# The sample's rows moved from the last to the first of five row blocks

**Profile.** One profiled execution on the slowest core, in us unless ns is written; L12 is line 12 of the kernel. 1 busy time (PEld: TensorE's weight loads), 2 busy tenths in 40 slices (PEclk: granted clock), 3 DMA queues, 4 the chain that ended last, 5 costly groups with the idle time before them and its releaser, 6 DMA issues.

```text
span 2093.1 us, 33530 instructions; the slowest of 8 cores (2059.1 to 2093.1 us)
## 1 busy us (share of the span) xinstructions
PE 1530.7 (73%) x13424; PEld 741.1 (35%) x13424; DVE 851.9 (41%) x1517; ACT 751.9 (36%) x1354; POOL 126.4 (6%) x168
## 2 busy tenths in 40 slices
PE   4645556776879958777799687787996666578955
PEld 1312452332345513333455233234552222344433
DVE  1426232244654332346544324565433254324322
ACT  3524232354533332536333325453332233320121
POOL 0211000000100010000000100000000111000000
PEclk9666556897989978879899789889997777688968
DMA  8996941389953233524231335242322759113376
GB/s 156 108 131 70 107 58 62 100 140 155 122 118 123 72 137 94 111 66 79 78 122 72 125 99 119 79 76 73 122 72 79 173 178 177 52 52 91 133 274 246
DMA packets 116356, 235.64 MB, mean 113 GB/s; under 512 B 29552, under 2 KB 89328, under 8 KB 104560
## 3 DMA queue, kind: packets, MB, share of 16 engines
q0 software_dynamic: 96336, 103.26, 31.0%
q1 hardware_dynamic: 19872, 130.26, 18.3%
HBM read 284.11 MB, written 40.57 MB: 155 GB/s over the span
## 4 chain that ended last, share of the span: by engine, by line
PE 54%; DMA 14%; DVE 13%; ACT 10%; issue 7%; POOL 1%; SPq 0%; DVEq 0%; ACTq 0%; POOLq 0%
PE ps L1017 11%; PE ps L1005 9%; PE ps L974 7%; DMA sb_xring<-w_in 6%; PE ps L696 3%; PE ps L583 3%; PE ps L985 3%; DMA wbf<-w_b_out 2%; PE ps L860 2%; DMA sb_yring<-wbf 1%; PE ps L784 1%; PE ps L772 1%; DMA sb_arx<-xp 1%; PE ps L849 1%; DVE sb_arx L1325 1%
## 5 line engine op out<-in xcount | busy, mean ns | idle before, releaser
L1005 PE MATMUL ps<-sb_hT,sb_yring 128*128 128x512 bf16 (+1 forms) x1280 | 269.2, 365 | 5.7 <-DMA sb_yring<-wbf 4.6
L1017 PE MATMUL ps<-sb_yring,sb_ary 128*128 128x512 bf16 (+1 forms) x1088 | 256.1, 382 | 11.3 <-DMA sb_yring<-wbf 10.5
L696 PE MATMUL ps<-sb_hT,sb_xring 128*128 128x512 bf16 (+1 forms) x560 | 137.2, 408 | 60.6 <-DMA sb_xring<-w_in 40.9
L974 PE MATMUL ps<-sb_hT,sb_yring 128*128 128x512 bf16 (+1 forms) x640 | 163.1, 411 | 19.9 <-DMA sb_yring<-wbf 9.3
L1615 DVE TENSOR_TENSOR sb_ary<-sb_ary 128x512 bf16<-128x512 f32 (+1 forms) x160 | 94.7, 596 | 192.1 <-ACT sb_ary L1294 191.5
L1588 DVE SCALAR_TENSOR_TENSOR sb_ary<-sb_ary,ps 128x512 f32<-128x512 f32 (+1 forms) x80 | 47.4, 593 | 294.9 <-PE ps L974 209.8
L1294 ACT ACTIVATE sb_ary<-ps 128x512 f32<-128x512 f32 (+1 forms) x160 | 82.4, 521 | 220.5 <-PE ps L1005 219.6
L1005 PEld LDWEIGHTS ps<-sb_hT,sb_yring 128*128 128x128 bf16 x1280 | 107.8, 105 | 130.3 <-issue 39.8
L1017 PEld LDWEIGHTS ps<-sb_yring,sb_ary 128*128 128x128 bf16 (+1 forms) x1088 | 99.7, 99 | 122.8 <-issue 19.3
L583 PE MATMUL ps<-sb_hT,sb_xring 128*128 128x512 bf16 (+1 forms) x480 | 94.4, 355 | 20.1 <-DMA sb_xring<-w_in 18.5
L974 PE MATMUL ps<-sb_oT,sb_yring 128*128 128x512 bf16 (+1 forms) x320 | 81.1, 383 | 35.8 <-ACT sb_ary L1272 35.8
(11 more groups left out here) (272 smaller groups left out, 2376.6 us busy)
## 6 DMA issues: line engine op xcount, KB each, us to landing
sb_yring<-wbf SPq DMA_DIRECT2D x90, 1024.0 KB, 6.1
sb_xring<-w_in POOLq DMA_DIRECT2D x35, 1024.0 KB, 11.4
sb_yring<-wbf SPq DMA_DIRECT2D x40, 768.0 KB, 5.8
wbf<-w_up POOLq DMA_DIRECT2D x8, 1024.0 KB, 19.4
wbf<-w_down POOLq DMA_DIRECT2D x8, 1024.0 KB, 22.5
sb_ary<-xp POOLq DMA_DIRECT2D x16, 512.0 KB, 9.6
y_p<-sb_ary POOLq DMA_DIRECT2D x16, 512.0 KB, 4.1
sb_arx<-xp POOLq DMA_DIRECT2D x12, 512.0 KB, 6.5
```

What stands on the lines that cost most here:

```text
L696: m = e.matmul(pst[i % 2][:, 0:w], W[:, k, c:c + 128], h[:, k, 0:w], start=k == 0, stop=k == 7)
L974: m = e.matmul(p, w(at, k), rhs, start=k == 0, stop=k == ng - 1)
L1005: m = e.matmul(p, wu[:, k, (fb % 4) * 128:(fb % 4 + 1) * 128], h[:, k, 0:n], start=k == 0, stop=k == 7)
L1017: m = e.matmul(p, Y.aT[:, k, i * 128:i * 128 + r], wd[k // 8][:, k % 8, :], start=k == 0, stop=k == 15)
```

**Starting point.**

| | before |
|---|---|
| median of 3 runs (lowest, highest) | 2101.62 us (2097.78, 2135.86) |
| the profiled execution, its span | 2094.68 us, 2093.1 us |
| spans of the eight cores | 2059.1 to 2093.1 us |
| granted TensorE clock, by core | 0.822 to 0.832 |
| PE, DVE, ACT busy | 73%, 41%, 36% of the span |
| chain that ended last | PE 54%, DMA 14%, DVE 13%, ACT 10%, issue 7% |
| `xring<-w_in` in that chain | 6% |
| rounding (`wbf<-w_b_out`) in that chain | 2% |

**Computes.**

```python
h = rmsnorm(x)                      # x: 2048 prompt rows or 64 sample rows per core, 1024 wide
u = h @ W_in                        # 1024 x 5888: HGRN2 q,f,i,g | RWKV-7 r,k,v,lora | two gates
o_a, S_a = hgrn2(u_a, S_a0)         # 4 heads, 128x128 state, chunks of 64 rows
o_b, S_b = rwkv7(u_b, u_b_prev, S_b0)   # 8 heads, 64x64 state
x = x + (sigmoid(g_a) * (o_a @ W_a) + sigmoid(g_b) * (o_b @ W_b)) @ W_out
x = x + relu(rmsnorm(x) @ W_up)**2 @ W_down      # 1024 -> 4096 -> 1024
y = rmsnorm(x)
```

**Patch.** The sample becomes block 0 and the prompt blocks 1 to 4. Period 0 is now the sample's branch part alone, period 1 the first prompt block's branch part beside the sample's dense part (0.5 dense step for each branch step), period 5 the last prompt block's dense part. `c0` is the number of a prompt block's first chunk. The sample's states move from GpSimd's queue to SyncE's, ahead of the first dense weights; their constants get one place at the end of `ary` and are loaded once. The roundings are dealt out anew: 4 and 8 in period 0 (6 and 10 before), 8 and 6 in period 1 (6 and 4 before).

```diff
-SAMPLE = 4
+SAMPLE, LAST = 0, 4
...
-ROUNDED_BEHIND = {(0, 5): 6, (0, NX): 10, (1, 5): 6, (1, 7): 4}
+ROUNDED_BEHIND = {(0, 5): 4, (0, NX): 8, (1, 5): 8, (1, 7): 6}
...
-GR = [Group(b, 512, [4 * b + i for i in range(4)], 128, 64, 8, 2, 5, False) for b in range(4)] + [Group(4, 64, [16], 64, 4, 16, 1, 1, True)]
+GR = [Group(0, 64, [16], 64, 4, 16, 1, 1, None, True)] + [Group(b + 1, 512, [4 * b + i for i in range(4)], 128, 64, 8, 2, 5, 8 * b, False) for b in range(4)]
...
-        credit += (room or 1.0) * DENSE_PER_PART
+        credit += (room or 1.0) * share
...
-DENSE_PER_PART = 0.75
+
+SAMPLE_SHARE, PROMPT_SHARE = 0.5, 0.75
...
+        csts = ary[:, YA - 1024:YA].bitcast(BF16)
...
-            if g.id == 3:
-                e.wait_ge(*on("o_wkp"))
+            if g.is_s:
+                for q in range(4):
+                    e.wait_ge(*on(f"o_wks{q}"))
 
...
         def sp(e):
+            e.dma_start(out=N.xin[0][0:64, :], in_=xs).then_inc(*land("first"))
+            e.dma_start(out=N.xin[1][0:16, :], in_=shs).then_inc(*land("xin_s"))
             e.dma_start(out=pv[:, 0:NPV], in_=pv_d).then_inc(*land("pv"))
-            for i in range(4):
-                e.dma_start(out=N.xin[i][:], in_=xp[i * 128:(i + 1) * 128, :]).then_inc(*land(f"first{i}"))
-                if i == 0:
-                    e.dma_start(out=pbc[:, PB_GMIX:PB_GMIX + D], in_=pb_d[:, PB_GMIX:PB_GMIX + D]).then_inc(*land("gmix"))
+            e.dma_start(out=pbc[:, PB_GMIX:PB_GMIX + D], in_=pb_d[:, PB_GMIX:PB_GMIX + D]).then_inc(*land("gmix"))
             e.dma_start(out=cstf[:], in_=cstf_d).then_inc(*land("cstf"))
             e.wait_ge(*on("gmix"))
             e.dma_start(out=pbc[:, PB_GMLP:NPB], in_=pb_d[:, PB_GMLP:NPB]).then_inc(*land("pbc"))
+            e.wait_ge(*on("hf", 16))
+            e.dma_start(out=sh_s, in_=N.hf[3:64:4, :]).then_inc(*land("o_shs"))
+            sp_hgrn_states(e)
+            sp_rwkv_states_in(e)
             for n in range(NBLK * NY):
                 b, p = divmod(n, NY)
...
+            e.dma_start(out=csts, in_=csts_d).then_inc(*land("csts"))
             rounding = iter(range(NY))
...
                         e.dma_start(out=sh_p, in_=N.hf[127:128, :]).then_inc(*land("o_shp"))
-                    if g.is_s:
-                        e.wait_ge(*on("hf", 16))
-                        e.dma_start(out=sh_s, in_=N.hf[3:64:4, :]).then_inc(*land("o_shs"))
                     for p in range(NX):
                         if p >= 2:
...
-                        if g.is_s and p == 3:
-                            pool_hgrn_states(e)
                     if b + 1 < NBLK:
                         pool_x(e, b + 1, 0)
                         pool_x(e, b + 1, 1)
                         for _ in range(ROUNDED_BEHIND.get((b, NX), 0)):
                             pool_round(e, next(rounding))
-                    if b == 3:
+                    if b == LAST:
                         e.wait_ge(*on("Sh", 31))
                         e.dma_start(out=hg_p.rearrange("h k v -> k h v"), in_=Sh[:]).then_inc(*land("o_hgp"))
...
-                e.wait_ge(*on("o_y0", g.id))
-
-        def pool_hgrn_states(e):
+            if g.id == LAST:
+                for i in range(len(g.tiles)):
+                    e.wait_ge(*on(f"o_y{i}", g.id))
+
+        def sp_hgrn_states(e):
             B = HB[SAMPLE]
             after_norm(e, GR[SAMPLE])
-            e.dma_start(out=B.csts, in_=csts_d).then_inc(*land("csts_h"))
             for j in range(4):
                 if j >= 2:
                     e.wait_ge(*on(f"o_hgs{j % 2}", j - 2))
                 e.dma_start(out=B.s0f[j % 2], in_=shg[:, j, :, :].rearrange("b k v -> k b v")).then_inc(*land(f"s0f{j % 2}", j))
                 if j >= 1:
-                    pool_hgrn_state_out(e, j - 1)
-            pool_hgrn_state_out(e, 3)
-
-        def pool_hgrn_state_out(e, j):
+                    sp_hgrn_state_out(e, j - 1)
+            sp_hgrn_state_out(e, 3)
+
+        def sp_hgrn_state_out(e, j):
             e.wait_ge(*on("hst_dve.s0", j))
             e.dma_start(out=hg_s[:, j, :, :].rearrange("b k v -> k b v"), in_=HB[SAMPLE].s0f[j % 2]).then_inc(*land(f"o_hgs{j % 2}", *([j] if j < 2 else [])))
 
-        def pool_rwkv_states(e):
+        def sp_rwkv_states_in(e):
             B = RB[SAMPLE]
             after_hgrn(e, GR[SAMPLE])
-            e.dma_start(out=B.csts, in_=csts_d).then_inc(*land("csts_r"))
             e.dma_start(out=B.esel[0:64, :], in_=esel_d).then_inc(*land("esel"))
             for q in range(4):
                 e.dma_start(out=B.s0n[q], in_=swk[:, 2 * q:2 * q + 2, :, :].rearrange("b h i k -> (h i) b k")).then_inc(*land(f"s0n{q}"))
+
+        def sp_rwkv_states_out(e):
+            B = RB[SAMPLE]
...
-                run_period(pe_branch(e, GR[b]) if b < NBLK else (), pe_dense(e, GR[b - 1]) if b else iter(()))
+                run_period(pe_branch(e, GR[b]) if b < NBLK else (), pe_dense(e, GR[b - 1]) if b else iter(()), SAMPLE_SHARE if b == 1 else PROMPT_SHARE)
```

More of the change, by code:

```diff
@@ L141 @@
     pass
-Group = collections.namedtuple("Group", "id n tiles rows csz nch nci nlev is_s")
-GR = [Group(b, 512, [4 * b + i for i in range(4)], 128, 64, 8, 2, 5, False) for b in range(4)] + [Group(4, 64, [16], 64, 4, 16, 1, 1, True)]
+Group = collections.namedtuple("Group", "id n tiles rows csz nch nci nlev c0 is_s")
+GR = [Group(0, 64, [16], 64, 4, 16, 1, 1, None, True)] + [Group(b + 1, 512, [4 * b + i for i in range(4)], 128, 64, 8, 2, 5, 8 * b, False) for b in range(4)]
 def together(*gens):
@@ L159, in together, with run_period @@
             yield 1.4
-def run_period(branch, dense):
+def run_period(branch, dense, share):
     credit = 0.0
     for room in branch:
-        credit += (room or 1.0) * DENSE_PER_PART
+        credit += (room or 1.0) * share
         while credit >= 1.0:
@@ L277, in hgrn_buffers @@
                 B.s0f, B.s0b, B.vbd = [v16(A.f32(2048)) for _ in range(2)], v16(A.bf(2048)), v16(A.bf(2048))
-                B.csts = A.bf(2048)
+                B.csts = csts
             return B
-        HB = [hgrn_buffers(512, False)] * 4 + [hgrn_buffers(64, True)]
+        HB = [hgrn_buffers(64, True)] + [hgrn_buffers(512, False)] * 4
         def rwkv_buffers(n, is_s):
@@ L291, in rwkv_buffers @@
             if is_s:
-                B.csts, B.esel = A.bf(2048), A.f32(1024)
+                B.csts, B.esel = csts, A.f32(1024)
                 B.s0n = [v16(A.f32(1024)) for _ in range(4)]
@@ L323, in rwkv_buffers @@
             return B
-        RB = [rwkv_buffers(512, False)] * 4 + [rwkv_buffers(64, True)]
+        RB = [rwkv_buffers(64, True)] + [rwkv_buffers(512, False)] * 4
         Y = SimpleBuffers()
@@ L421, in sp @@
             e.dma_start(out=pbc[:, PB_GMLP:NPB], in_=pb_d[:, PB_GMLP:NPB]).then_inc(*land("pbc"))
+            e.wait_ge(*on("hf", 16))
+            e.dma_start(out=sh_s, in_=N.hf[3:64:4, :]).then_inc(*land("o_shs"))
+            sp_hgrn_states(e)
+            sp_rwkv_states_in(e)
             for n in range(NBLK * NY):
                 b, p = divmod(n, NY)
+                if n == YSLOTS:
+                    sp_rwkv_states_out(e)
                 if n >= YSLOTS:
@@ L471, in pool @@
                         e.wait_ge(*on("wkp_sb"))
-                        e.dma_start(out=wk_p.rearrange("h i k -> i h k"), in_=RB[0].ysq[0][0:64, :].rearrange("p (h k) -> p h k", h=8)).then_inc(*land("o_wkp"))
-                    if g.is_s:
-                        pool_rwkv_states(e)
+                        e.dma_start(out=wk_p.rearrange("h i k -> i h k"), in_=RB[LAST].ysq[0][0:64, :].rearrange("p (h k) -> p h k", h=8)).then_inc(*land("o_wkp"))
                 else:
@@ L502, in pool_norm_in @@
                 e.dma_start(out=N.xin[i][0:g.rows, :], in_=src).then_inc(*land(f"xin{i}", g.id))
-            if g.is_s:
-                e.dma_start(out=N.xin[1][0:16, :], in_=shs).then_inc(*land("xin_s"))
         def pool_res_in(e, g):
@@ L617, in pe_hgrn @@
                         if i:
-                            e.wait_ge(*on("hs_dve.St", 8 * b + 2 * i - 2 + ci))
+                            e.wait_ge(*on("hs_dve.St", g.c0 + 2 * i - 2 + ci))
                         for j in range(4):
                             m = e.matmul(ps[:, j, :], B.kt_tm[i][rs, j * 128:(j + 1) * 128], B.v_tm[i][rs, j * 128:(j + 1) * 128], start=True, stop=True)
-                        m.then_inc(*inc("su_mm", 8 * b + 2 * i + ci))
+                        m.then_inc(*inc("su_mm", g.c0 + 2 * i + ci))
                 yield
@@ L632, in pe_hgrn @@
                     for ci in range(2):
-                        c = 8 * b + 2 * i + ci
+                        c = g.c0 + 2 * i + ci
                         if c:
@@ L668, in pe_hgrn @@
             if not g.is_s:
-                e.wait_ge(*on("hs_dve.St", 8 * b + 7))
+                e.wait_ge(*on("hs_dve.St", g.c0 + 7))
             else:
@@ L798, in pe_chain @@
             for ci in range(2):
-                n = 8 * b + 2 * i + ci
```

(25 more changed lines are left out.)

**Effect.** Slower: a run takes 1.4% more time than it did.

The changed kernel takes 2124.97 us (median of 3 runs, 2124.78 to 2132.69); before it was 2101.62. The ratio is 1.0139 with an interval of 1.0108 to 1.017: 1.4% slower, some 29 us. The profiled execution spans 2123.3 us; its cores span 2097.1 to 2123.3 us at clocks of 0.810 to 0.871.

What follows compares the result with a forecast made beforehand. The sample's long branch chain of small steps loses its cover as its dense part gains one, nearly cancelling: 285 + 370 + 1260 + 206 = 2121 us. Predicted 2118 us, range 2065 to 2170.

Steps and rivals of the forecast that it cites:

- The sample's branches alone: Period 0: a chain of small steps, 319 us beside dense work before, put at 285 us alone.
- The last prompt block's dense part alone: End of the kernel: 768 matmuls make 166 us; norms between, final norm and store add an estimated 40; about 206 us.
- hide its weight stream: Period 1: the sample's dense part, 90 us alone at the end before, should hide its weight stream beside prompt branches.
- The first prompt block's period: Period 1: repeats the old period 0, less start-up, plus the sample's dense steps woven into a latency chain; 370 us.
- the start-up: Period 1: some 30 us of the old period 0 that would not recur when the first prompt block comes second.
- the woven dense steps: Period 1: the sample's dense steps, 44 us of PE, woven into the first prompt block's latency chain.
- The three full periods: Middle of the kernel: they keep their make-up at 420 us each, so 1260 us stay.
- The way to the other side: Start: sample's branches only 230 us, first prompt block's 335, kernel 2035 us; faster by over 2% given 0.12.

**Why the prediction was right.**

The outcome, 1.4% slower, is a difference of two large terms. (Old order: the sample last; new order: the sample first. Roundings: the copies that turn the dense weights to bf16 in HBM.) Moving the sample to the front leaves its branches alone at the start: they cost 185 us beside the last prompt block's dense part and cost 281 us alone, 96 lost. Its dense part, which took 90 us alone at the end, costs 34 beside the first prompt block's branches, 56 won. The rest of the profile moved by 10.

- The sample's branches alone, forecast at 285 us: 280.8. Right, and for the stated reasons. It was 319 us beside dense work, less what the woven steps cost the chain, plus what the roundings cost it. In the old order, with the prompt's MLP steps kept out until the branches were done, the branches were 60 us shorter, at 259; in the new order, with 24 of the 26 roundings left out, they were 16 us shorter, at 264.8. That this is a chain of small steps is clearest in its RWKV-7 half: 146.3 us with the roundings, at a DMA share of 1.03, and 146.2 without them, at 0.47.
- The last prompt block's dense part alone, forecast at 206 us: 203, of which 27.6 us for each group of 128 MLP matmuls, as read before.
- The sample's dense part was to hide its weight stream beside prompt branches: mostly. It costs 34 us instead of 90. Held back after its first 16 steps until the branches were done, it cost 34 to 37 us more again, so this gain is shown in its larger part.
- The first prompt block's period, forecast at 370 us: 389.5, the one mis-sized term. It was built as 355, less 30 for the start-up, plus 44 for the woven dense steps. The start-up was not saved: its first branch matmul ran at 28.6 us when the block came first, and 24.5 us after the period's start when it came second, since norm and load of rows stand there in either case. That saved 4 and not 30. The rest, 389.5 less 351.5, is 38 for the woven steps, by subtraction. The roundings hardly enter: without them the two periods are 303.9 and 335.0 us, 31 apart in place of 34. The eight roundings ahead of the last two branch pieces did stall TensorE for longer than the six before (48.2 us for piece 6 against 22.8), but in the old order the roundings beside the RWKV-7 steps cost about as much again, in waits that name no engine (32 us of that period's chain, 3 without roundings).
- The three full periods, forecast at 1260 us: 1249.7. The error of 20 above and this one, with 4 and 3 of the other terms, cancel to 2 in the sum (2121 forecast, 2123.3 in the trace). The closeness to 2118 is partly luck.
- The way to the other side, branches in 230 us and the first prompt block's period in 335, would have needed more than the roundings gone: with them left out these were 265 and 335, and even then the new order was the slower one, 2056.9 us against 2045.2.

Where the lost 96 us are: the cover of the prompt's MLP was worth 25 us. In the old order, with only these steps held back until the sample's branches were done, the kernel ran 1.2% slower (interval 0.7% to 1.7%): 78 us of dense work came into the open and the branches were only 60 us shorter. The roundings around the exposed branches are 16 us (280.8 us against 264.8), which fits the runs: the gap between the orders was 1.4% with roundings and 0.6% without. These two are shown by runs. The rest is read from traces alone. The projections of the last prompt block, 43.5 us for 192 matmuls, now run in the open; in the old order they ran inside the first half of the sample's branches, and could not be held back there, since the branches must wait for them. But that first half is no shorter without them: 118.6 us in the new order without roundings, 117 in the old order with the MLP held back. So the projections filled waits in the old order, or the first loads of the program, which now stand before these branches (27.6 and 20.1 us for the first branch weights), have taken their place; no run separates the two. Some 12 us are left, of which the last store is about 8 (its final norm ends at 2115.5 us and the span at 2123.3); no run separates them either.

That moving roundings would mend the start was wrong. With the 14 of the first prompt block's period placed otherwise the new kernel gained 0.5% (not clear of noise by itself), and with six of the first period moved the old one gained 0.5% too: that cost belongs to both orders, 52 and 55 us of the first prompt block's period. In the prompt's branches the roundings cost in either place (the sample's RWKV-7 half did not feel them): what TensorE no longer waited for a weight piece came back in part at other pieces and in waits that name no engine. And an eye-catching stretch of DMA in the chain is no measure of what its removal gives. Of 119 us in the new order TensorE stood idle for 48, and of 74 in the old one for 23.

**What to carry to other kernels.**

Cover is worth less than the work it hides: 78 us of dense matmuls woven into a latency chain slowed that chain by 60 us. When a short block is moved between periods, work out the pair cost minus the solo cost for both of its parts; here the part that waited for transfers when alone (90 us for 44 us of PE) cost 34 in company, while the chain of steps, 185 us in company, cost 281 alone. Of a transfer in the chain, first ask how long the engine that needs it stood idle for it.

**What the runs showed of the hardware.**

The granted clock follows the company that a chain keeps. The stretch of the sample's branches behind their last weight piece ran at 0.79 with MLP matmuls in it and at 0.50, 1.2 GHz throughout, without them; in the next stretch, of back-to-back matmuls, it was 0.94. The Trainium skill, TensorE: Matmul & The Clock Gate, Part 1, says that a clock gate lets half or all of the pulses through by how busy the engine has been; this trace agrees. The bare stretch was still the shorter by 52 us (111.5 against 163.7), so the lower clock cost this chain less than the woven steps did; no run separates the two.

TensorE can wait for something that no semaphore shows. In the old order's first period it stood idle seven times for 1.2 to 5.5 us while roundings ran beside the RWKV-7 steps, 25 us in all; with six more roundings there it was ten times, 37 us, and with the roundings left out not once for over 1 us. In the DMA records of the two traces each of the seventeen waits ends 2.2 to 2.9 us after a 16 KB packet begins on the queue that the profile calls "instruction". So it is likely that the loading of TensorE's own program is late beside these copies. That is a reading of traces; no run tests it by itself.

The sample's states moved from GpSimd's queue to SyncE's, the profile's bytes stayed nearly the same (235.6 and 235.1 MB), and the packets under 512 B rose from 29552 to 45920. The stores of the RWKV states, in rows of 256 B, took 5.8 us in the median on the old queue in period 4, 22.5 on the new one among roundings, and 3.8 there without roundings: what ran beside them made more of a difference than the queue. The Trainium skill, DMA: Bandwidth & Descriptors, Specifications, names 512 B as the least transfer for full rate; no run here tests that by itself.
